# Projections of the first two attentions as three fp32r products, with the raw weights in other places

**Profile.** How to read it: one execution, slowest core, us unless ns; L and a number is a source line. 1 busy time by engine, 2 the same in 40 slices (tenths; PEclk the granted TensorE clock), 3 DMA queues, 4 the chain that set the end, 5 groups by cost and what they waited for, 6 DMA issues and landing times.

```text
span 1820.6 us, 23922 instructions
## 1 busy us (share of the span) xinstructions
PE 1747.7 (96%) x9028; PEld 1041.9 (57%) x9028; DVE 799.2 (44%) x1398; ACT 465.6 (26%) x691; POOL 22.1 (1%) x68
## 2 busy tenths in 40 slices
PE   7999999999999999999999997999999989999997
PEld 6874433333333333333333336775999978769997
DVE  2444313223223132231313133334999758657675
ACT  2211111111111111111111113553433355443342
POOL 1000000000000000000000000000000000000000
PEclk9998999999999999999999998999999989999999
DMA  8988899999999999999999996773889369626662
GB/s 260 320 322 336 379 426 428 428 429 428 429 428 428 429 428 429 428 428 429 428 429 428 428 402 226 235 255 99 267 276 276 93 182 292 219 78 190 195 183 69
DMA packets 199549, 585.44 MB, mean 322 GB/s; under 512 B 10828, under 2 KB 151444, under 8 KB 174516
## 3 DMA queue, kind: packets, MB, share of 16 engines
q1 hardware_dynamic: 196416, 583.58, 83.3%
q10 hardware_dynamic: 3092, 1.30, 0.3%
HBM read 583.78 MB, written 1.08 MB: 321 GB/s over the span
## 4 chain that ended last, share of the span: by engine, by line
issue 98%; POOL 1%; POOLq 0%; DVE 0%; DVEq 0%
POOL stats L624 1%; POOLq L623 0%; DVE x_rows L1694 0%; POOLq L596 0%; DVE ps L1692 0%; DVEq L1693 0%; POOL mask_causal L597 0%; POOL mask_strict L597 0%; POOL identb L597 0%; POOL uinc L597 0%; POOL ustrict L597 0%; POOL ltri L597 0%; POOL flip L597 0%; POOLq L618 0%; POOL scratch L619 0%
## 5 line engine op out<-in xcount | busy, mean ns | idle before, releaser
L1090 PE MATMUL ps<-big,scratch 128*64 128x512 f32 x1360 | 300.1, 594 | 13.2 <-DMA big<-in_moe_w_gate_up 12.4
L1815 DVE TENSOR_TENSOR scratch<-ps,scratch 128x512 f32<-128x512 f32 x32 | 22.2, 692 | 643.9 <-PE ps L1102 643.9
L930 PE MATMUL ps<-x_split,w_split 128*128 128x256 f32 x1344 | 243.6, 283 | 0.1
L1090 PEld LDWEIGHTS ps<-big,scratch 128*64 128x64 f32 x1360 | 95.8, 137 | 212.6 <-issue 182.8
L930 PEld LDWEIGHTS ps<-x_split,w_split 128*128 128x128 f32 x1344 | 212.2, 192 | 3.6 <-DVE w_split L1497 0.5
L933 PE MATMUL ps<-x_split,w_split 128*128 128x256 f32 x672 | 190.2, 283 | 0.0
L1119 PE MATMUL ps<-big,scratch 128*64 128x512 f32 x704 | 157.8, 601 | 0.0
L1090 PE MATMUL ps<-weights_and_columns,scratch 128*64 128x512 f32 x688 | 152.3, 594 | 5.4 <-DMA weights_and_columns<-in_moe_w_gate_up 5.4
L1388 ACT ACTIVATE scratch<-ps 128x1024 f32<-128x1024 f32 x32 | 32.8, 1024 | 435.4 <-PE ps L1090 435.4
L971 PE MATMUL ps<-down_split,act_split 128*128 128x512 f32 x528 | 128.3, 392 | 2.0 <-DVE act_split L1939 1.8
L1228 ACT ACTIVATE w_split<-weights_and_columns 128x2048 fp32r<-128x2048 f32 x44 | 84.1, 1917 | 175.1 <-PE ps L933 147.7
(11 more groups left out here) (337 smaller groups left out, 2142.0 us busy)
## 6 DMA issues: line engine op xcount, KB each, us to landing
big<-in_moe_w_gate_up SPq DMA_DIRECT2D x85, 2048.0 KB, 31.6
big<-in_moe_w_down SPq DMA_DIRECT2D x44, 2048.0 KB, 32.1
weights_and_columns<-in_moe_w_gate_up SPq DMA_DIRECT2D x41, 2048.0 KB, 30.3
weights_and_columns<-in_moe_w_down SPq DMA_DIRECT2D x20, 2048.0 KB, 34.6
scratch<-in_w_mod SPq DMA_DIRECT2D x56, 512.0 KB, 6.0
weights_and_columns<-in_w_ffn_gate SPq DMA_DIRECT2D x44, 512.0 KB, 4.1
weights_and_columns<-in_w_ffn_up SPq DMA_DIRECT2D x44, 512.0 KB, 5.6
weights_and_columns<-in_w_ffn_down SPq DMA_DIRECT2D x44, 512.0 KB, 5.3
```

The lines of the kernel that those rows point to most:

```text
L930: mm(bank(4 + 2 * s + c, T), hi[:, c, k, :].bitcast(F32R), xs[:, k, part, :].bitcast(F32R), start=(k == 0 and part == 0), stop=False, skip ...
L1090: last = mm(bank(n, HALF, slice(CAP * c, CAP * (c + 1))), xeT[:, k, :], w[k][:, c * D + n * HALF:c * D + (n + 1) * HALF], start=(k == 0), ...
```

**Timings so far.**

- median of 3 runs: 1823.23 us (1823.19 to 1825.05)
- profiled execution, its own time: 1822.56 us
- its span: 1820.6 us
- TensorE (PE) busy: 1747.7 us, 96%
- VectorE (DVE) busy: 799.2 us, 44%
- ScalarE (ACT) busy: 465.6 us, 26%
- DMA: 585.44 MB, mean 322 GB/s
- granted TensorE clock, mean: 0.983

**Task.**

```python
def moba_attention(x, w_in, w_out, rel_bias):
    qkv = (x @ w_in).reshape(B, S, 3, H, Dh)      # w_in is 1024 x 3072
    ...
    p = jax.nn.softmax(logits, axis=-1)
    ...
    return o @ w_out

# first block
h = layer_norm(ALPHA * h + moba_attention(h, a_w_in, a_w_out, rel_bias), ln_g[0], ln_b[0])
h = layer_norm(ALPHA * h + moe_ffn(h, ...), ln_g[1], ln_b[1])
# two layers follow; each projects q, k and v from modulated rows with w_qkv (1024 x 3072) in the same way
def stick_breaking_attention(q, k, v):
    ...
    after = lax.cumsum(log_1mb, axis=3, reverse=True) - log_1mb
    a = jnp.where(strict, jnp.exp(log_beta + after), 0.0)
```

**Modification.** Groups 1 to 7 of the first two attentions take `qkv_split`; group 0 stays in fp32 (`qkv_whole`). ScalarE makes the high parts of the tokens and of each group's weights (`tokens_high`, `pair_split_high`), VectorE the low parts (`tokens_low`, `pair_split_low`), one group ahead, in the buffers that the third attention and the feed-forward networks use (`x_split`, `w_split`). These lie in `big`, so that the accumulators and the rows of the modulations and the second raw pair move. The second raw pair (`pairs[1]`) has its Q part in `LNC`, where the norm vectors lie later, its K part in the rows buffer `YB`, and its V part in the token columns `XT`; the loads and their waits follow. In the second attention VectorE adds a modulation row ahead of `softplus_sum`, and ScalarE does `heads_out` behind `softplus_tail`. Loads ahead of the experts change order, and the bias and gain rows of the gates are loaded later. The diff, cut:

```diff
-R_PAIR = (18432, 14336)
+R_WLO1, R_WHI1 = 12288, 18432
+PARTS = (-3, 18, 42)
...
-        macc = [[chunk(R_ACC + r * D) for r in range(3)], [chunk(R_ACC + r * D) for r in range(4)],
+        macc = [[chunk(R_GTG1 + r * D) for r in range(3)], [chunk(R_GTG1 + r * D) for r in range(4)],
                 [chunk(R_FFN + r * D) for r in range(3)], [chunk(R_BMOD + r * D) for r in range(2)]]
-        mstream = [[chunk(12288 + r * D) for r in range(3)],
+        mstream = [[chunk(R_GTG1 + 3 * D), chunk(R_WLO1 + D), chunk(R_WHI1 + D)],
                    [SC[:, 4096 + r * D:4096 + (r + 1) * D] for r in range(4)],
                    [SC[:, 4096 + r * D:4096 + (r + 1) * D] for r in range(3)],
                    [XT[:, 4 * r:4 * r + 4, :].rearrange("p k t -> p (k t)") for r in range(2)]]
         gate_sums = [OT[:, 4 * n:4 * n + 4, :].rearrange("p k t -> p (k t)") for n in range(2)]
-        pairs = [[w.rearrange("p (c k n) -> p c k n", c=3, k=KD) for w in
-                  (G[:, :, :].rearrange("p s n -> p (s n)"), R[:, R_PAIR[p]:R_PAIR[p] + 6 * D])] for p in range(2)]
+        pairs = [[w.rearrange("p (k n) -> p k n", k=KD) for w in
+                  (G_flat[:, 2 * D * c:2 * D * (c + 1)] for c in range(3))],
+                 [LNC[:, :, :].rearrange("p a n -> p (a n)").rearrange("p (k n) -> p k n", k=KD),
+                  YB[:, :, :].rearrange("p t n -> p (t n)").rearrange("p (k n) -> p k n", k=KD), XT]]
         gtg = [GTG0[:, :, :], R[:, R_GTG1:R_GTG1 + 2 * D].rearrange("p (a n) -> p a n", a=2)]
         bmod_rows = [YB[:, 0:1, :],
-                     R[:, R_BMOD:R_BMOD + 2 * D].rearrange("p (a n) -> p a n", a=2),
-                     LNC[:, 1:2, :]]
+                     LNC[:, :, :], LNC[:, 1:2, :]]
...
-        vrow = YB
+        vrow = part(6528, 512).rearrange("p (l n) -> p l n", l=2)
...
+            def part_used(p, g):
+                sp.wait_ge(part_low, PARTS[p] + 3 * g + 3)
             def attention_loads(p):
                 pair_weights(p, 0)
                 if p == 1:
                     sp.wait_ge(ew_used, n_items * SLOTS)
-                if p == 0:
-                    mod_rows(p, 0)
-                pair_weights(p, 1)
-                if p == 1:
                     for n in range(4):
                         out_weights(p, n)
                     sp.wait_ge(x_updated, TT)
-                    mod_rows(p, 0)
+                mod_rows(p, 0)
+                pair_weights(p, 1, (0,))
+                if p == 1:
+                    sp.wait_ge(xt_turned, 12)
+                pair_weights(p, 1, (1,))
                 mod_rows(p, 1)
-                for g in (2, 4):
-                    sp.wait_ge(qkv_done, NG * p + g)
-                    mod_rows(p, g, [lambda c=c: pair_weights(p, g // 2 + 1, (c,)) for c in range(3)])
-                    if p == 1:
-                        mod_rows(p, g + 1)
-                    else:
-                        mod_rows(p, g + 1, [lambda n=n: out_weights(p, n) for n in (g // 2 * 2 - 2, g // 2 * 2 - 1)])
-                mod_rows(p, 6, [lambda: gate_rows(p)])
-                mod_rows(p, 7)
+                sp.wait_ge(qkv_done, NG * p + 1)
+                sp.wait_ge(xlo_ready, p + 1)
+                pair_weights(p, 1, (2,))
+                part_used(p, 1)
+                mod_rows(p, 2, [lambda c=c: pair_weights(p, 2, (c,)) for c in range(3)])
+                mod_rows(p, 3, [] if p else [lambda n=n: out_weights(p, n) for n in range(2)])
+                part_used(p, 3)
+                mod_rows(p, 4, [lambda c=c: pair_weights(p, 3, (c,)) for c in range(3)])
+                mod_rows(p, 5, [] if p else [lambda n=n: out_weights(p, n) for n in range(2, 4)])
                 if p == 0:
+                    part_used(0, 5)
+                    mod_rows(0, 6, [lambda: ahead_slots(0, 2)])
+                    mod_rows(0, 7, [lambda: ahead_slots(2, 1)])
+                    part_used(0, 7)
+                    gate_vectors(0, 0)
                     sp.dma_start(LNC[:, 0, :], bcast(a["ln_g"][0, 0])).then_inc(lnc_loaded, 16)
                     sp.dma_start(LNC[:, 1, :], bcast(a["ln_b"][0, 0])).then_inc(lnc_loaded, 16)
+                else:
+                    mod_rows(p, 6)
+                    mod_rows(p, 7)
...
+                if L == 0:
+                    part_used(1, 7)
+                    sp.wait_ge(modfin_cols, 2)
+                    for n in range(2):
+                        gate_vectors(1, n)
...
             sp.wait_ge(qkv_done, NG)
-            expert_pair(0, 4, 8)
-            expert_pair(0, 5, 10)
             sp.dma_start(w_rt, rows_of(a["moe_w_router"][0])).then_inc(rt_w, 16)
+            expert_pair(0, 2, 4)
             sp.wait_ge(mod_summed, MOD_SUMS[1])
             expert_pair(0, 3, 6)
-            ahead_slots(0, 2)
+            expert_pair(0, 4, 8)
             sp.dma_start(b_dn_rows, a["moe_b_down"][0]).then_inc(b_dn_loaded, 16)
             sp.wait_ge(y_done, 1)
             sp.dma_start(b_gu_rows, a["moe_b_gate_up"][0]).then_inc(b_gu_loaded, 16)
-            ahead_slots(2, 1)
             sp.wait_ge(y_done, 2)
...
-            def qkv(p, g, before_v):
-                m = g // 2
-                if p == 1 or m > 0:
-                    pe.wait_ge(pair_w[m % 2], 48 * (2 * p + m // 2 + m % 2))
-                w = pairs[p][m % 2]
+            def qkv_whole(p, before_v):
+                if p == 1:
+                    pe.wait_ge(pair_w[0], 96)
                 for c, b in enumerate((0, 1, V_BANK[p])):
                     if c == 2:
                         last.then_inc(qk_done, 1)
                         before_v()
-                        if not (p == 0 and g == 0):
-                            pe.wait_ge(v_evac, g + NG * p)
-                    if p == 0 and g == 0:
+                        if p == 1:
+                            pe.wait_ge(v_evac, NG)
+                    if p == 0:
                         pe.wait_ge(first_w[c], 16)
                     for k in range(KD):
-                        last = mm(bank(b, T), w[:, c, k, (g % 2) * P:(g % 2 + 1) * P], XT[:, k, :], start=(k == 0),
+                        last = mm(bank(b, T), pairs[0][c][:, k, 0:P], XT[:, k, :], start=(k == 0),
                                   stop=(k == KD - 1))
                 last.then_inc(qkv_done, 1)
-            def qkv_split(g, before_v):
-                for c, b in enumerate((0, 1, V_BANK[2])):
+            def qkv_split(p, g, before_v):
+                for c, b in enumerate((0, 1, V_BANK[p])):
                     if c == 2:
                         last.then_inc(qk_done, 1)
                         before_v()
-                        pe.wait_ge(v_evac, g + NG * 2)
-                    pe.wait_ge(part_low, g * 3 + (c + 1))
+                        pe.wait_ge(v_evac, g + NG * p)
+                    pe.wait_ge(part_low, g * 3 + (PARTS[p] + c + 1))
                     hi, lo = (w[c].rearrange("p (k n) -> p k n", k=KD) for w in (qhi, qlo))
                     for k in range(KD):
...
+                if p < 2:
+                    pe.wait_ge(xlo_ready, p + 1)
...
+            def tokens_high(p):
+                act.drain()
+                act.wait_ge(xt_dve, 2 * p + 1)
+                fn(xs[:, :, 0, :].bitcast(F32R), XT, ACT.Copy).then_inc(xhi_whole, 1)
...
+            def pair_split_high(p, g, c):
+                m = g // 2
+                if p == 1 or m > 0:
+                    act.wait_ge(pair_w[m % 2], 48 * (2 * p + m // 2 + m % 2))
+                else:
+                    act.wait_ge(first_w[c], 16)
+                fn(qhi[c].rearrange("p (k n) -> p k n", k=KD).bitcast(F32R),
+                   pairs[m % 2][c][:, :, (g % 2) * P:(g % 2 + 1) * P], ACT.Copy).then_inc(part_high, 1)
...
                 ahead = (g + 1, half + s, 1 - s)
+                split = p < 2 and not first and not last
+                if p < 2 and first:
+                    for c in range(3):
+                        pair_split_high(p, 1, c)
                 evacuate(p, g)
+                if p == 1 and not first:
+                    weights_from_sums(g - 1)
                 if p == 2 and not last:
                     part_split_high(*ahead, 0)
-                if not first:
-                    if p == 1:
-                        weights_from_sums(g - 1)
-                    else:
-                        turned_probs(p, g - 1)
+                if split:
+                    pair_split_high(p, g + 1, 0)
+                if p != 1 and not first:
+                    turned_probs(p, g - 1)
+                if split:
+                    pair_split_high(p, g + 1, 1)
                 value_columns(p, g)
+                if split:
+                    pair_split_high(p, g + 1, 2)
                 if p < 2:
                     value_rows(p, g, s)
                     if p == 0 and first:
...
                     part_split_high(*ahead, 1)
                     part_split_high(*ahead, 2)
                 if p == 1:
+                    softplus_tail(g)
```

(95 more changed lines are left out.)

**Forecast.** The prediction took TensorE to bound both changed attentions. It summed 21 us saved - 7 - 5 (late V part) - 1 (DMA queues) = 8 us, so 1815 us; it predicted 1814.5 us, range 1806 to 1821.

**Outcome.** The edit hardly moved the run time (+0.28%).

The change makes the kernel slightly slower: 1829.57 us median of 8 runs (1827.63 to 1835.44) against 1824.68 us for the kernel before beside it. The ratio is 1.0028, 95% interval 1.0016 to 1.0040. The profiled execution took 1830.91 us; its span is 1829.2 us, 8.6 us longer than before. The medians are only 4.9 us apart: the profiled execution before lay 2.1 us under its median, the one after 1.3 us above.

A forecast was written before the change was run, and what follows sets the result against it.

The forecast's parts named there:

- 1 us for all other queueing: First attention: its DMA queues, already 0.94 busy, were taken to cost 1 us more.
- TensorE bounds both attentions, and a group saves 1.5 us: Both changed attentions: TensorE almost without gaps; fp32r saves about 1.5 us a group, 21 us over seven groups in each.
- The splits of tokens and weights on ScalarE and VectorE cost nothing directly: Both attentions: 2.9 and 3.4 us a group fit steps of 10.5 to 13.3 us, VectorE in the first only just.
- The late V part: Second raw pair's V load, queued behind group 1's modulation rows: TensorE loses 6 to 7 us in first attention, 5 in second.
- The landing: Three rows and 1 MB at 340 GB/s land about 7.5 us after first issue: near 46 and 1136 us.
- Later pairs arrive in time: Raw weight pairs after the second, in both attentions: claimed to arrive in time, with no loss charged.
- The expert stage shifts with its start: Expert stage: claimed only to shift with its start, with no term of its own in the sum.
- The way to the other side: First attention: queues and VectorE saturate, every step waits; with both late V parts 1829 us; slower overall given 0.07.

**Why the prediction was wrong.**

**The main cause.** The prediction said some 9 us faster; the kernel became 0.28% slower. The measured outcome comes from the load of the V part of the second raw weight pair, which stands in the SyncE queue behind modulation rows that wait for VectorE's sums. The prediction charged 12 us for it in both attentions together and 1 us for all other queueing; the trace shows 21.4 us and 6.6 us. Moving that one load ahead of the rows, with nothing else changed, took the time from 1829.57 to 1808.53 us; the kernel before, run beside the latter, took 1825.33 us.

**TensorE bounds both attentions, and a group saves 1.5 us: right, and a little small.** An undisturbed step shrank from 12.26 to 10.53 us in the first attention and from 14.82 to 13.08 us in the second, 1.73 us each. That is the bare difference between 10.36 us for a group in fp32 and 8.64 us for its 72 fp32r products at 0.12 us. The allowance for the starts of the blocks was not needed. Counted with undisturbed steps, the seven steps of the first attention save 12.1 us and those of the second 11.1 us, where the first of the seven saves only 0.7 us: 23 us, not 21.

**The splits of tokens and weights on ScalarE and VectorE cost nothing directly: right.** With the load moved, steps of 10.5 us stand with all the splits in them.

**The late V part: the mechanism was right, its price was the failed step.** The prediction saw the V part queued behind the modulation rows, and the copy of V behind it, so that TensorE stands at the transposes of V. It let TensorE lose 6 to 7 us there in the first attention and 5 in the second. The step in question, from the scores of the second group to those of the third, took 23.0 us instead of 10.5, and 22.0 instead of 13.1: 12.5 and 8.9 us. Two things were mis-sized.

- The landing. The prediction had the data near 46 us; ScalarE could start at 51.62 us. The first scores, and with them VectorE's sums, came 2.9 us later than before (40.42 against 37.55 us); that moves TensorE by as much and does not lengthen its wait. What lengthens it is that from the first row's issue to the use went 10.4 us, not 7.5. The wait on TensorE was 9.8 us, and 7.2 us in the second attention.
- The clock. The granted clock fell to half within the wait and stayed there from 50 to 60 us. TensorE issued products every 0.21 us instead of 0.12 until then. The prediction had no term for it. That is the rest, about 2.7 us in the first attention (12.5 - 9.8) and 1.7 us in the second. The section "Wait — 56ns, not 53.3ns?" of the Trainium skill's page "TensorE: Matmul & The Clock Gate" puts the distance between back-to-back matmuls of N columns at N / 1.2 GHz in the cold array. For 256 columns that gives 213 ns, an estimate from the page's rule; the trace agrees with 0.21 us.

**"Later pairs arrive in time": wrong.** The prediction put nothing for them, and 1 us for the busy DMA queues. In the first attention the raw pairs that start with groups 4 and 6 also had their parts threaded between modulation rows. TensorE waited 0.8 us at group 3 and 3.9 us at group 5; with the half clock behind it, the two steps took 1.0 and 5.6 us more than 10.53. With every pair issued ahead of the modulation rows these waits were gone and the kernel took 1803.68 us, ratio 0.9882 (0.9866 to 0.9899). So these waits too come from the order of the queue, although the DMA engines were 0.98 to 1.00 busy between 60 and 100 us: the idle stretch from 30 to 41 us had room for one of the pairs. The rate is not free either. With the pairs early the modulation rows land late: VectorE waited 3.4 us for one, made a low part late by it, and one step of TensorE took 12.0 us instead of 10.5.

**"The expert stage shifts with its start": off by 1.5 us in this trace.** Routing and the first expert took 3.6 us longer and the other experts 2.1 us less. In the first of these stretches the granted clock was 0.50 from 162.4 to 182.9 us; before it was 0.50 from 158.8 to 169 us. Why it fell earlier was not tested. It did so with the V load moved forward and with all pairs moved forward as well (39.1 and 39.3 us from the row transposes to the second expert's gather, against 36.7). With only the V copy put ahead of the splits it did not: that kernel, with the same work there, took 36.9 us. So the 3.6 us are no fixed price of the change. Routing and all experts together took 954.6 us before, 956.2 us after, and 953.8 to 957.4 us in the variants.

**The start: not foreseen, 2.9 us.** The expansion of the position biases began at 7.06 us instead of 5.88, which holds ScalarE's first columns up, and TensorE's wait for the bias tiles was 3.1 us instead of 2.6; the four matmuls behind it (eight records) ran mostly at half clock and took 5.37 us instead of 3.67. All the variants but one had their first scores near 33.6 us or later, with half clock in these matmuls; that one had full clock there and its first scores at 31.6 us. The cause of the later beginning was not tested.

With measured terms the sum is: -23.2 us for the products, +12.5 and +8.9 for the late V part, +6.6 for the later pairs, +2.9 for the start, +1.5 for routing and experts, and -0.5 for the rest: 8.7 us, against 8.6 us between the spans. The terms are read from one traced execution of each kernel, and they account for the traces; the start, and routing with the experts, are terms that differ between the variants as much as they differ here. The medians are 4.9 us apart.

**The way to the other side gave 1829 us, and the kernel took 1829.57: that is luck.** It had queues and VectorE saturated and every step of the first attention waiting. Of the fourteen steps four were long, and one load moved forward was enough to turn the result.

Two other explanations were tried and fell. Sharing the token columns is harmless: with the V part of groups 2 and 3 in a place of its own and loaded early, the kernel took 1809.88 us, the same as with the load only moved. And the order on ScalarE, which makes the V copy stand behind two splits, is not the cause: with the copy first the kernel took 1828.78 us, and TensorE waited 8.7 and 6.3 us for the low part of the weights instead of 9.8 and 7.2 us for the V copy.

**What to carry to other kernels.**

When a buffer gets a second use, its load moves in the queue: ask not only when the place is free and when the data is needed, but what every entry ahead of it in the same queue waits for. Here a load of 1 MB whose place was free at 25 us went out at 43 us. Where TensorE will wait for several microseconds, add the half clock behind the wait to its price; here that made 9.8 us into 12.5. Fill an idle stretch of DMA with the loads that a later step stands on, before the ones that pace themselves.

**What the runs showed of the hardware.**

- A load's issue is held by the waits ahead of it in its engine's stream, though the DMA engines themselves are idle: 0.01 busy from 40 to 42 us, with the load held until 42.97 us. With the rows put behind it, it went out at 25.84 us. The Trainium skill's page "DMA: Bandwidth & Descriptors", section "Queues, rings and completion order", says that each DMA engine consumes descriptors in ring order. Here the 1 MB issued behind 1.5 MB of rows was used 8.6 us after its issue, where 1 MB alone would take about 3 us at 340 GB/s, an estimate from the rate before; that fits with ring order and does not prove it.
- The granted clock fell to 0.50 near 50 us, after TensorE had stood still since its last matmul of group 1 at 44.5 us, and was back at 1.00 at 60 us, after 5.6 us of work at half speed from 54.3 us on. The waits of 3.88 us at group 5 and 3.12 us at the start were followed by half clock too, the waits of 2.64 us at the start of the kernel before and 0.83 us at group 3 were not. The length of the wait does not decide it: at the same place of the start, 1.72 us with the V load moved forward were followed by half clock, and 2.93 us with the last pair early as well were not.
- The same matmuls of 256 columns take 0.12 us each in fp32r at full clock and 0.43 us in fp32 (3.45 / 8), so three products cost 0.36 us against 0.43: 17% less, 1.73 us of 10.4 a group.
